# A decoder trunk on eight cores: inputs turned first, window-2 pooling as one difference, output gains inside the turn, squares summed in pairs

**Profile.** The page is one execution under the profiler, slowest core; times in us unless marked ns, Lnnn a source line. Parts: engine busy times, 40 slices in busy tenths (PEclk is TensorE's granted clock), DMA queues, the critical chain, the costliest instruction groups (busy, mean ns, idle before and its releaser), DMA issues.

```text
span 2891.1 us, 40307 instructions; the slowest of 8 cores (2874.9 to 2891.1 us)
## 1 busy us (share of the span) xinstructions
PE 2779.9 (96%) x16192; PEld 1433.8 (50%) x16192; DVE 1620.3 (56%) x2770; ACT 1071.2 (37%) x1747; POOL 440.6 (15%) x623
## 2 busy tenths in 40 slices
PE   3789999999989999999999999999998999999998
PEld 2355545555535555544444555545544555556445
DVE  2753675566565666477447324656567565743333
ACT  2322435343465444133123214434356444414003
POOL 3111221121111111132112110111111110001110
PEclk7799999999989999999999999999999999999999
DMA  8049364778564556455654554568765464445661
GB/s 144 21 80 125 52 80 56 134 108 118 103 106 68 68 69 94 59 73 73 81 66 59 79 70 55 73 114 128 109 110 100 61 82 53 54 58 111 90 83 67
DMA packets 408598, 241.05 MB, mean 83 GB/s; under 512 B 44958, under 2 KB 398654, under 8 KB 408380
## 3 DMA queue, kind: packets, MB, share of 16 engines
q0 software_dynamic: 365936, 181.70, 50.6%
q1 hardware_dynamic: 42044, 56.50, 6.1%
q10 hardware_dynamic: 432, 0.29, 0.0%
HBM read 392.20 MB, written 28.83 MB: 146 GB/s over the span
## 4 chain that ended last, share of the span: by engine, by line
PE 90%; DVE 4%; ACT 2%; DMA 2%; issue 1%; POOL 0%; SPq 0%; ACTq 0%; DVEq 0%
PE ps L562 90%; DVE hT L594 1%; DMA arena<-xin 1%; DVE arena L599 1%; ACT hT L577 1%; DMA ngs<-arena 1%; ACT arena L577 1%; DVE xT L594 1%; DVE arena L594 1%; ACT L577 0%; DVE gb L584 0%; ACT rstd L577 0%; SPq L614 0%; DVE arena L584 0%; POOL fslot L614 0%
## 5 line engine op out<-in xcount | busy, mean ns | idle before, releaser
L562 PE MATMUL ps<-hT,fslot 128*128 128x512 bf16 (+1 forms) x7040 | 1359.6, 350 | 23.2 <-DVE hT L594 20.2
L562 PEld LDWEIGHTS ps<-hT,fslot 128*128 128x128 bf16 x7040 | 633.6, 99 | 687.7 <-DVE hT L594 44.2
L562 PE MATMUL ps<-gb,fslot 128*128 128x512 bf16 (+1 forms) x3376 | 649.0, 349 | 3.0 <-DVE gb L584 2.7
L577 ACT ACTIVATE fth<-ps 128x512 f32<-128x512 f32 (+1 forms) x440 | 231.7, 531 | 883.1 <-PE ps L562 807.1
L584 DVE TENSOR_TENSOR gb<-fth,ps 128x512 bf16<-128x512 f32 (+1 forms) x440 | 266.1, 607 | 494.6 <-PE ps L562 468.3
L614 POOL DMA_DIRECT2D fslot<-ffn_w x270 | 234.8, 871 | 1640.1 <-PE ps L562 1609.3
L562 PEld LDWEIGHTS ps<-gb,fslot 128*128 128x128 bf16 x3376 | 302.5, 98 | 320.3 <-issue 5.8
L584 DVE TENSOR_TENSOR xT<-ps,xT 128x512 f32<-128x512 f32 (+1 forms) x576 | 325.4, 607 | 134.0 <-PE ps L562 133.7
L577 ACT ACTIVATE arena<-arena 128x256 f32<-128x256 f32 (+4 forms) x432 | 215.7, 533 | 350.3 <-DVE arena L599 116.4
L562 PE MATMUL ps<-hT,gslot 128*128 128x512 bf16 (+1 forms) x1440 | 289.2, 351 | 38.9 <-DVE hT L584 35.3
L577 ACT ACTIVATE arena<-ps 128x512 f32<-128x512 f32 (+5 forms) x410 | 211.0, 538 | 302.1 <-PE ps L562 274.3
(11 more groups left out here) (59 smaller groups left out, 1409.0 us busy)
## 6 DMA issues: line engine op xcount, KB each, us to landing
fslot<-ffn_w POOLq DMA_DIRECT2D x234, 512.0 KB, 7.1
gslot<-gla_w_in POOLq DMA_DIRECT2D x32, 512.0 KB, 7.1
arena<-sg_in SPq DMA_DIRECT2D x64, 256.0 KB
ngs<-arena SPq DMA_DIRECT2D x64, 256.0 KB
fslot<-ffn_w POOLq DMA_DIRECT2D x36, 384.0 KB, 6.1
arena<-xin SPq DMA_DIRECT2D x17, 512.0 KB
y<-arena SPq DMA_DIRECT2D x17, 512.0 KB
gslot<-gla_w_in POOLq DMA_DIRECT2D x32, 256.0 KB, 6.4
```

The lines of the kernel that those rows point to most:

```text
L562: return P.add("pe", lambda e: e.matmul(out, lhsT, rhs, start=start, stop=stop), reads=[lhsT, rhs], writes=[out], took=max(k, 128) / 2400. ...
L577: return P.add("act", lambda e: e.activation(out, in_, func, bias=bias, scale=scale), reads=reads, writes=[out], took=took)
```

**Old kernel.**

| what | value |
|---|---|
| time, median of 3 (lowest, highest) | 2894.46 us (2888.89, 2896.44) |
| the profiled execution: time; span of its slowest core | 2892.66 us; 2891.1 us |
| TensorE (PE) busy | 2779.9 us, 96% of the span |
| VectorE (DVE), ScalarE (ACT), GpSimd (POOL) busy | 1620.3, 1071.2, 440.6 us |
| PE busy within 0 to 40, 40 to 72, 72 to 100 us | 21.8, 5.5, 19.9 us, granted clock 0.98, 0.50, 0.62 |
| PE busy within 100 to 145, 145 to 217 us | 37.6, 64.7 us, granted clock 0.81, 0.93 |
| PE busy within 700 to 850, 2100 to 2250 us | 138.4, 139.0 us, granted clock 0.94, 0.95 |
| PE busy within 2865 to 2892 us | 18.3 us, granted clock 0.81 |

**Computes.**

```python
def rmsnorm(x, g):
    return x * lax.rsqrt(jnp.mean(x * x, axis=-1, keepdims=True) + EPS) * g

def swiglu(h, w1, w3, w2):
    return (jax.nn.silu(h @ w1) * (h @ w3)) @ w2

def pool_mixer(u, ctx, pos, w_pool, scale):   # windows 2, 4, 8, 16 for four groups of 256 channels
    ext = jnp.concatenate([zeros, ctx, u], axis=1)
    cs = jnp.cumsum(ext, axis=1)
    sums = cs[:, 16:] - lag                   # trailing sum of each group's window
    pooled = sums / jnp.minimum(pos + 1, window)
    y = jnp.einsum('btgc,gcd->btgd', pooled - u, w_pool) * scale
    return y, ext[:, -15:]

def trunk(x, ...):
    for i in range(4):
        h = rmsnorm(x, norm_mix[i])
        y = pool_mixer(h, ...) if i % 2 == 0 else gla_mixer(h, ...)
        x = x + y
        x = x + swiglu(rmsnorm(x, norm_ffn[i]), ffn_w1[i], ffn_w3[i], ffn_w2[i])
    return rmsnorm(x, norm_final), ...        # and the new states
```

**Modification.** Eight things change together. (1) All input tiles are turned as float32, and tiles 2 and 3 move from the first SwiGLU stage into stage 0, between the pooling chunks of tile 0; the burst of weight loads (`pump_all`) moves from behind the first of these chunks to behind the eighth. (2) Window 2 is pooled as previous row less this row, with the half put into the scale. (3) Except in stage 0, GpSimd adds the upper four chunks of squares to the lower four, and four ones products take the place of eight. (4) Each pair of squares is a step of its own, which needs only its two chunks of the residual, and the next norm's squares are woven into the last steps of the mixer. (5) The output turn multiplies by a diagonal of the gains on the raw residual; the reciprocal root comes per token and is applied in the eviction, by ScalarE and VectorE in turns, with six staging buffers for two. (6) The first block of each SwiGLU stage goes tile by tile, and in the first stage each tile's down products come before the next tile. (7) The blocks are 6, 8, 8 in all stages but the last. (8) `merge` may also take a side step when the main step would wait for longer.

```diff
@@ merge
-            if not free:
-                pick = heads[0] if len(heads) == 1 else min(heads, key=lambda s: (max(dry(s, False), now), s.seq))
-            elif max(P.at["dve"], P.at["act"]) <= now + behind:
+            if free and max(P.at["dve"], P.at["act"]) <= now + behind:
                 for s in heads:
                     if dry(s, False) <= now + slack:
                         pick = s
                         break
+            if pick is None:
+                cand = []
+                for s in heads:
+                    t = max(dry(s, False), now)
+                    if not free or P.work > 0.0:
+                        cand.append((t, s.seq, s))
+                if cand:
+                    t, _, s = min(cand)
+                    if not free or t + slack < dry(qm[0], False):
+                        pick = s
@@ build_program
+        for j in range(2):
+            ps2 = vecs[:, V_PSC + j * 8:V_PSC + j * 8 + 2]
+            ts1("dve", ps2, ps2, 0.5, ALU.mult)
...
-            sizes = {1: (6, 8, 8), 8: (6, 6, 6, 4)}.get(p, (8, 8, 6))
+            sizes = (6, 6, 6, 4) if p == 8 else (6, 8, 8)
@@ norm_stat_steps
             def ones(cs):
                 for c in cs:
-                    mm(got["b"][:, 0:n], onesb[:, :], hT[:, c, t0:t0 + n], start=(c == 0), stop=(c == NCH - 1))
-
-            def s1():
-                sq(0)
-                sq(2)
+                    mm(got["b"][:, 0:n], onesb[:, :], hT[:, c, t0:t0 + n], start=(c == 0),
+                       stop=(c == (3 if pair else NCH - 1)))
             def s2():
-                sq(4)
-                sq(6)
+                if pair:
+                    lo, hi = hT[:, 0:4, t0:t0 + n], hT[:, 4:8, t0:t0 + n]
+                    tt("pool", lo, lo, hi, ALU.add)
+                    return
                 got["b"] = banks.get()
                 ones(range(0, 4))
             def s3():
-                ones(range(4, 8))
+                if pair:
+                    got["b"] = banks.get()
+                ones(range(0, 4) if pair else range(4, 8))
...
-            return [Step(s1, need, urgent=True, lane=lane), Step(s2, lane=lane), Step(s3, lane=lane)]
+            return [Step(lambda c=c: sq(c), [("xm",) + k[1:] + (c + 1,) for k in need], lane=lane) for c in (0, 2, 4, 6)] + [
+                Step(s2, lane=lane), Step(s3, lane=lane)]
+        def weave(body, tail):
+            at = len(body) - 4
+            out = body[:at + 2]
+            for i in range(2):
+                out += [tail[i], body[at + 2 + i]]
+            return out + tail[2:]
@@ ffn_steps
                     for t in (0, 1):
                         for pr in range(g // 2):
                             steps += abs_[pr, t]
-                    steps += [ys[m, t] for t in (0, 1) for m in range(NCH)]
+                        steps += [ys[m, t] for m in range(NCH)]
...
-                order = [(pr, t) for pr in range(g // 2) for t in tiles]
+                if bi == 0:
+                    order = [(pr, t) for t in tiles for pr in range(g // 2)]
+                else:
+                    order = [(pr, t) for pr in range(g // 2) for t in tiles]
@@ input_steps
-            plain = si in HALVES[0]
+            plain = True
@@ pool_prompt_steps (pool_sample_steps alike)
+                    if w == 2:
+                        if si == 0:
+                            cp("dve", Eb[:, 15:16], Eb[:, 16:17])
+                        tt("dve", hT[:, c, t0:t0 + n], Eb[:, 15:15 + n], Eb[:, 16:16 + n], ALU.subtract)
+                        return
                     scan(Wb[:, 0:n], Eb[:, 16:16 + n], Eb[:, 16 - w:16 - w + n],
@@ pool_steps
-                steps += pool_sample_steps(l, need) if t == SAMPLE else pool_prompt_steps(l, t, need)
-                steps += norm_steps(t, V_FFN + l * 8, give=[("fn", l, t)])
+                pair = l + half > 0
+                ns = norm_steps(t, V_FFN + l * 8, give=[("fn", l, t)], pair=pair)
+                if t == SAMPLE:
+                    steps += pool_sample_steps(l, need, pair) + ns
+                else:
+                    steps += weave(pool_prompt_steps(l, t, need, pair), ns)
@@ final_steps
-        ystg = [FA.f(1024) for _ in range(2)]
+        ystg = [FA.f(1024) for _ in range(6)]
...
+                    ts1("dve", dg[:, c, :], ident, vcol(V_FIN, c), ALU.mult)
...
+                    for x in range(nt):
+                        for c in range(NCH):
+                            mm(b[:, x * 8:x * 8 + 8], hT[:, c, t0 + x * 128:t0 + (x + 1) * 128], onesb[:, 0:8],
+                               start=(c == 0), stop=(c == NCH - 1))
...
+                            mm(pb[:, cc * 128:(cc + 1) * 128], xT[:, c, t0 + x * 128:t0 + (x + 1) * 128], dg[:, c, :])
...
+                        if hf == 0:
+                            act(o_, got[i][:, :], AF.Copy, scale=rs[:, x * 8:x * 8 + 1])
+                        else:
+                            ts1("dve", o_, got[i][:, :], rs[:, x * 8:x * 8 + 1], ALU.mult)
+                            dma("sp", y_out[tg * 128:(tg + 1) * 128, :], st)
...
-                        stt(x, x, vcol(V_FIN, c), got["rs"][:, 0:n], ALU.mult, ALU.mult)
...
-                        cp("act", st[:, hf * 512:(hf + 1) * 512], pb[:, :])
@@ stage 0
-                side[p] += input_steps(0) + p0[:3] + input_steps(1) + p1[:3]
-                side[p] += p0[3:4] + [Step(pump_all, urgent=True)] + p0[4:] + p1[3:]
+                side[p] += input_steps(0) + p0[:6] + input_steps(1) + p1[:6]
+                more = [s for si in (2, 3) for s in input_steps(si)]
+                per = (len(more) + 7) // 8
+                for c in range(NCH):
+                    side[p] += p0[6 + c:7 + c] + more[c * per:(c + 1) * per]
+                side[p] += [Step(pump_all, urgent=True)] + p0[14:] + p1[6:]
                 side[p] += input_steps(SAMPLE) + p2[:1] + p2[1:]
                 continue
-            if p == 1:
-                for t in HALVES[half]:
-                    side[p] += input_steps(t)
```

More of the change, by code:

```diff
@@ L707, in build_program, with norm_stat_steps @@
         counts = [rsn]
-        def norm_stat_steps(t, got, need=(), lane=0):
+        def norm_stat_steps(t, got, need=(), lane=0, pair=True):
             t0, n = STS[t]
@@ L735, in s3, with norm_steps @@
                 got["rs"] = rs
-            return [Step(s1, need, urgent=True, lane=lane), Step(s2, lane=lane), Step(s3, lane=lane)]
-        def norm_steps(t, gbase, need=(), give=(), lane=0):
+            return [Step(lambda c=c: sq(c), [("xm",) + k[1:] + (c + 1,) for k in need], lane=lane) for c in (0, 2, 4, 6)] + [
[6 more added lines that the diff above has]
+            return out + tail[2:]
+        def norm_steps(t, gbase, need=(), give=(), lane=0, pair=True):
             t0, n = STS[t]
@@ L745, in apply @@
                         ALU.mult, ALU.mult)
-            return norm_stat_steps(t, got, need, lane) + [
+            return norm_stat_steps(t, got, need, lane, pair) + [
                 Step(lambda: apply(range(0, 4)), urgent=True, lane=lane),
@@ L824, in ffn_steps @@
                 ys = {(m, t): yy(bi, g, m, t, t == tiles[-1] and (m % 2 == 1),
-                                 [("x", l, t)] if final and m == NCH - 1 else ())
+                                 ([("xm", l, t, m)] + [("x", l, t)] * (m == NCH - 1)) if final else ())
                       for m in range(NCH) for t in tiles}
@@ L933, in build_program, with pool_prompt_steps @@
         counts.append(ebn)
-        def pool_prompt_steps(l, si, need=()):
+        def pool_prompt_steps(l, si, need=(), pair=True):
             j = l // 2
@@ L963, in chunk, with pool_sample_steps @@
                 return s
-            return (norm_stat_steps(si, got, need) + [Step(chunk(c), urgent=True) for c in range(NCH)]
+            return (norm_stat_steps(si, got, need, pair=pair) + [Step(chunk(c), urgent=True) for c in range(NCH)]
                     + pool_mm_steps(j, si))
-        def pool_sample_steps(l, need=()):
+        def pool_sample_steps(l, need=(), pair=True):
             j = l // 2
@@ L995, in s @@
                     cp("pool", ES[:, :, 15:23], USc[:, :].rearrange("p (b t) -> p b t", b=16))
+                    if w == 2:
+                        tt("dve", hT[:, c, t0:t0 + n].rearrange("p (b t) -> p b t", b=16), ES[:, :, 14:22],
+                           ES[:, :, 15:23], ALU.subtract)
+                        return
                     scan(SWN[:, :], ESF[:, 16:384], ESF[:, 16 - w:384 - w], 0.0, ALU.add, ALU.subtract)
@@ L1015, in outs @@
                     dma("sp", nps[j][b, 7:15, :], STG[0][b * 8:(b + 1) * 8, :])
-            steps = [Step(s0, urgent=True)] + norm_stat_steps(si, got, need)
+            steps = [Step(s0, urgent=True)] + norm_stat_steps(si, got, need, pair=pair)
             for c in range(NCH):
@@ L1368, in gla_steps @@
                 st(Bu.get("w1"), lane=BA)
+                ns = [None] * 3
+                if Bu and Bu["h"] == 3:
```

(79 more changed lines are left out.)

**Forecast.** TensorE was taken to bound the kernel, busy 2780 of 2891 us. Terms of 31 - 6 + 7 + 25 + 11 + 5 - 11 gave 62 us less, 2832 us; predicted 2830 us, range 2795 to 2862.

**After the run.** Run time stayed within half a per cent, down by 0.41%.

The changed kernel takes 0.9959 of the time of the kernel before (95% interval 0.9948 to 0.9971), some 12 us less: 2883.42 us, median, against 2894.08 us. Runs disturbed by a lower clock on one die count in these two medians, but not in the ratios nor in the times of the experiments. The profiled execution took 2879.21 us, with a span of 2876.2 us.

What follows compares the result with a forecast made beforehand.

Steps and rivals of the forecast that it cites:

- The failed step: Norms outside stage 0: the wide GpSimd additions of squares, 34 in all, were allowed a loss of 2 us altogether.
- the forecast's other terms: Everything but ones products and additions: start 31 - 6 + 7, bf16 turns 11, end 5, weight slots a loss of about 3 us per stage.
- The rival of the forecast: Each of 34 additions waits on squares ahead of weight loads, starving TensorE about 100 us: 2932 us; slower given 0.05.
- The start: Pooling and first tiles: some 31 us gained, 6 taken back for later weights, about 7 from tile 0's down products first.
- the hold of 29 us: Start: second pooling chunk's copies and memset behind GpSimd's weight loads; loads moved after eight chunks take about 29 us off.
- TensorE's own work: TensorE's busy time shrinks: 25 us from fewer wide ones products and 11 us from fewer bf16 turns.
- The wide ones products: Norms: 112 of 288 products go, at up to 0.28 us each; counted as 25 us.
- The bf16 turns: Half of 264 leave TensorE's full stretch, 11 us; their float32 replacements fall into idle time.
- The end: Output: the scaling of 5.4 us and its wait go, eight evictions and 2 MB of stores stay; 5 us gained.
- The weight buffers: Tile-outer first blocks hold six weight slots until the short sample tile is through: about 3 us lost in each of three stages.

**Why the prediction was wrong in size.**

The direction was right; the size, 62 us less, was not: the kernel came down by 12 us, to 0.9959 of its time. (Differences between kernels are those of their ratios to the kernel before, which was timed beside each; they are good to some 7 to 11 us.)

**The failed step was the price of the additions on GpSimd.** So that TensorE has four ones products per norm in place of eight, GpSimd adds the squares in pairs. The prediction counted 25 us for the products saved and took off 2 us for all 34 additions, since no row of the kernel before showed a wide one. Each wide addition took 4.09 us, and TensorE waited 42.2 us for them. **With nothing but the engine of these additions changed, to VectorE (and the order of steps that the model makes of it), the kernel took 2831.7 us, 0.977 of the time before and 56 us less than the change as it stands.** That is the main cause of the small gain. On VectorE the addition took 1.22 us. Without any addition, and so with twice the ones products, the kernel took 2858.2 us, 27 us less than with them on GpSimd: there, halving the products cost more than it gave.

That last kernel also shows where the miss lies. Its 0.9866 is 39 us below the kernel before, and the forecast's other terms, 62 less 25 and with the 2 put back, come to 39 us as well. So the additions and the halved products, which were to give 23 us, took 27. That the other terms add up so exactly is luck: below, single ones are off on both sides.

The Trainium skill, page "GPSIMD Engine Reference", section "3.1 Elementwise — side-by-side cycle accounting", gives 4497 ns on GpSimd against 2293 ns on VectorE for an addition of 2048 float32 values per partition. The trace here agrees in kind, and has a wider gap for bf16: 4.09 against 1.22 us.

**Why an addition of 4 us costs so much on an engine that is 19% busy.** GpSimd's time was not short; most of the cost came from the order. The program puts steps in each engine's queue by a model that takes 2.29 us for such an addition, its formula for VectorE. So the ones products came into TensorE's in-order queue before their sums could be there, with ready work behind them. With the same addition on GpSimd entered in the model at 4.09 us, the waits on it fell to 14.8 us and the time by 38 us, to 2849.3 us. What the model could not see is the queue of weight loads. The three longest waits, of 12.9, 6.9 and 5.9 us, are 25.7 of the 42.2 us, and before each the addition stood behind loads, for 12, 3 and 2 us after its squares were ready; in the first case GpSimd began two of these loads 5 and 4 us after the instruction before. With the right price two of the three waits went and one of 9.0 us stayed. So price and queue worked together, and the runs do not say how much each would have cost alone.

**The rival of the forecast had the right place and the queue the wrong way round.** It said that additions ahead of weight loads could starve TensorE, 100 us in all. About half of that was lost, but for the other reason: the additions came late, behind loads; TensorE's waits on loads into the streaming weight buffers were 3.2 us in all. A slower kernel had been given one chance in twenty. Put alone into the kernel before, the additions and halved products did make it slower, by 2.5%, some 71 us; in the change the other parts outweighed them.

**The start was half right.** It was to give 32 us. Tile 0's first SwiGLU product did come 25 us earlier (86.0 to 61.3 us), tile 1's only 12 us earlier (126.1 to 114.4 us), and idle time of TensorE before 217 us fell by 18 us, 15.7 us of it filled with float32 turns of the input that had moved there. The granted clock of these 217 us was 0.88 in place of 0.81; what that gave by itself was not measured. The forecast said that the hold of 29 us behind GpSimd's weight loads would leave the path; a part of it moved. The loads were put behind the eighth chunk, and the small copies of tile 1 stood in the queue behind them, until 74.6 us; VectorE was held for 8.9 us there and for 7.4 us at tile 2. With the additions on VectorE these holds were 11.7 and 21.3 us, and with the copies there too the kernel took 2805.4 us, 26 us less: that is what the holds cost in that kernel.

**TensorE's own work was under-counted.** The wide ones products were to give 25 us; their busy time fell by 38.6 us (79.8 to 41.2), since the last norm's 32 went as well as the 112 counted. The bf16 turns gave 9.2 us of 11, while the float32 turns of the input grew by 15.7 us (32.2 to 47.9), in the stage before the first SwiGLU block, where TensorE had stood idle. In all TensorE was busy 30 us less.

**The end held:** from the last update of the residual to the end 20.4 us became 14.2, 6 us where 5 were forecast.

**The weight buffers were over-counted:** 9 us were set against blocks that go tile by tile and so hold weight buffers for longer, and TensorE waited 3.2 us for loads into these buffers in the whole run.

**What to carry to other kernels.**

Before work moves to an engine that looks idle, price it on that engine, and see what else stands in its queue: GpSimd was 15% busy, yet its queue held bursts of weight loads and the small copies on which VectorE waited. Where steps are ordered by a model, a wrong price misplaces the instructions that depend on the step, and in-order engines turn that into waits; correcting one number gave 38 us here. Moving a burst of loads only chose the next chain that it held here; taking the dependent copies out of that queue ended it.

**What the runs showed of the hardware.**

The same bf16 addition of 2048 values per partition took 4.09 us on GpSimd and 1.22 us on VectorE, a factor of 3.4. A weight load was 0.87 us of GpSimd's time, but in a burst the next could begin as much as 8.7 us after the end of the one before, and the copies of 0.2 us behind the burst stood until it was through.

Some of VectorE's instructions were much slower beside an addition on GpSimd. Its copies of four values from SBUF to SBUF, first in the kernel before, then in the changed one, by form:

```profile
L605 DVE COPY arena<-arena 128x4 f32<-128x4 f32 x32 | 5.5, 170 | 22.9 <-ACT arena L577 22.9
L613 DVE COPY arena<-arena 128x4 f32<-128x4 f32 x32 | 13.3, 414 | 37.4 <-ACT arena L585 37.4
```

Two of the 32 lie within additions and take over 3 us each, to the end of the addition (timeline of the changed kernel):

```profile
854.53 4.45 POOL L592 TENSOR_TENSOR hT<-hT 128x2048 bf16<-128x2048 bf16 x1 [9.90 <-ACT hT L585]
...
855.82 3.19 DVE L613 COPY arena<-arena 128x4 f32<-128x4 f32 x1 [0.69 <-ACT arena L585]
```

The product for the SwiGLU block, which reads PSUM, did not slow: begun at 235.1 us, within an addition from 234.9 to 239.0 us, it took 0.69 us, and its mean over all sizes was 607 ns before and after. With the additions on VectorE the same 32 copies took 6.3 us. So this took some 7 us of VectorE's time on this core; VectorE is busy for 55% of the span, so it is probably a small part of what the additions cost on GpSimd, which no run here separates.
